# Banks and queue order of the k, u, gating and convolution stages of a two-layer diffusion trunk

### What does this kernel compute?

```python
def even_mixer(h, s0, w_in, ret_decay_exp, gmlp_ws, gmlp_b, w_out):       # layer 0
    q, k, v, g, u, z = jnp.split(h @ w_in, ...)
    ...
    o, s_fin = bidir_retention(qf, kf, vf, log_gamma, s0)                 # 4 heads, chunks of 128
    o = o * lax.rsqrt(jnp.mean(o * o, axis=-1, keepdims=True) + EPS)      # over 256 values of a head
    ret_out = silu(g) * o
    u = gelu(u); zf = layer_norm(gelu(z))
    gm_out = u * (einsum("gpq,bnqgc->bnpgc", gmlp_ws, zc) + gmlp_b)
    return concat([ret_out, gm_out]) @ w_out, s_fin

def odd_mixer(h, w_in, conv_w, w_out, rows):                              # layer 1
    bg, cg, hv = jnp.split(h @ w_in, 3, axis=-1)
    xc = cg * hv
    yc = w[0] * left(xc) + w[1] * xc + w[2] * right(xc)                   # conv3
    return (bg * yc) @ w_out

for i in range(2):                                                        # D_MODEL 1024, D_FF 4096
    sh1, sc1, g1, sh2, sc2, g2 = silu(cond) @ w_mod + b_mod
    x = x + g1 * mixer(rms_norm(x) * (1 + sc1) + sh1)
    x = x + g2 * (relu(hmod2 @ w1) ** 2) @ w2
```

### What was edited?

Three places. (1) k and u: the order of banks (`kbank`, a new `ubank`), ACT's copies of q mixed with those of k, DVE's turned keys ahead of the next copy, and other banks and places for the other half's statistics. (2) Gating: the last three states get banks of their own, the g units and the modulations others, `final_state(11)` moves up, and the root and the normalised output of pair m + 6 are made between the two token groups of unit m, on ACT and DVE, for six units in place of four on PE. (3) Convolution: ACT does the edges and the middle tap of channel tile m - 1 (`middle`) behind the bias column of tile m.

```diff
@@ -490,7 +490,7 @@
                 readers[b + i] = [ac.at("kf", m)]
         def u_unit(m):
-            b = 2 * ((m + 1) % 3)
+            b = ubank[m]
             standing("u", ("u", m), m, b)
             readers[b] = [ac.at("u", m)]
             readers[b + 1] = [ve.at("uB", m)]
@@ -506,10 +506,10 @@
         u_unit(0)
         turned(2)
         u_unit(1)
+        other_stats(0, 3)
         turned(3)
-        other_stats(0, 6)
         u_unit(2)
-        other_stats(1, 6)
+        other_stats(1, 1)
         u_unit(3)
         mm.mark("piece", ("in0", 0, IN0["u"]))
@@ -693,18 +693,18 @@
         out_T(7)
         g_unit(0, between=6)
         final_state(10)
+        final_state(11)
         out_T(8)
-        final_state(11)
         g_unit(1, between=7)
         out_T(9)
         g_unit(2, between=8)
         out_T(10)
-        out_stats(9)
+        g_unit(3, between=9)
         out_T(11)
-        g_unit(3, between=10)
-        out_stats(11)
+        g_unit(4, between=10)
+        g_unit(5, between=11)
         readers[7] = [ac.at("rln", 11)]
-        for m in range(4, 8):
+        for m in range(6, 8):
             g_unit(m)
         phase_end("gate", mm)
@@ -989,9 +989,10 @@
             act.wait_ge(*mm.at("q", m0 + 1, 1))
             for m in (m0, m0 + 1):
                 act.activation(qk[:, m, 0, 512:768], PS[4 + m // 2][:, m % 2 * 256:m % 2 * 256 + 256], AF.Copy).then_inc(*ac.up("qTB", m))
-            for m in (m0, m0 + 1):
-                act.wait_ge(*ve.at("qdT", m))
-                act.activation(qk[:, m, 0, 0:512], PS[m][:, :], AF.Copy).then_inc(*ac.up("qT", m))
+
+        def q_out(m):
+            act.wait_ge(*ve.at("qdT", m))
+            act.activation(qk[:, m, 0, 0:512], PS[m][:, :], AF.Copy).then_inc(*ac.up("qT", m))
         def k_out(m):
             b = kbank[m]
@@ -1033,25 +1034,29 @@
         def u_out(m):
             act.wait_ge(*mm.at("u", m, 0))
-            act.activation(uT[:, m, 0:512], PS[2 * ((m + 1) % 3)][:, :], AF.Copy).then_inc(*ac.up("u", m))
+            act.activation(uT[:, m, 0:512], PS[ubank[m]][:, :], AF.Copy).then_inc(*ac.up("u", m))
         act.wait_ge(*ve.at("kd"))
+        q_out(0)
+        q_out(1)
         k_out(0)
+        q_out(2)
+        q_out(3)
         k_out(1)
         k_out(2)
         k_turned(0)
         k_out(3)
         k_turned(1)
         u_out(0)
+        other_square(0)
         k_turned(2)
-        other_square(0)
         u_out(1)
+        other_rms(0, 3)
         k_turned(3)
-        other_rms(0, 6)
         other_square(1)
         u_out(2)
         other_h(0)
-        other_rms(1, 6)
+        other_rms(1, 1)
         u_out(3)
         other_h(1)
         for t in range(4):
@@ -1133,32 +1138,30 @@
         state_out(9)
-        def g_out(m):
+        def g_out(m, between=None):
             if m >= 2:
                 act.wait_ge(*ve.at("mix", m - 2))
             for gi in (1, 0):
                 a, b_, c = GRPS[gi]
                 act.wait_ge(*mm.at("g", m, gi))
                 act.activation(gtmp[:, m % 2, a:b_], PS[gbank[("g", m)][gi]][:, 0:b_ - a], AF.Tanh, scale=0.5).then_inc(*ac.up("tanh", m, gi))
+                if between is not None and gi == 1:
+                    o_rms(between)
         o_square(7)
-        o_rms(6)
-        g_out(0)
+        g_out(0, between=6)
         state_out(10)
+        state_out(11)
         o_square(8)
-        state_out(11)
-        o_rms(7)
-        g_out(1)
+        g_out(1, between=7)
         o_square(9)
-        o_rms(8)
-        g_out(2)
+        g_out(2, between=8)
         o_square(10)
-        o_rms(9)
+        g_out(3, between=9)
         o_square(11)
-        o_rms(10)
-        g_out(3)
-        o_rms(11)
-        for m in range(4, 8):
+        g_out(4, between=10)
+        g_out(5, between=11)
+        for m in range(6, 8):
             g_out(m)
         phase_end("gate", ac)
@@ -1201,8 +1204,24 @@
             act.wait_ge(*mm.at(part, m, 1))
             act.activation(wbias[1][:, 3 * m + j, :], PS[pbank[(part, m)] + 1][:, 256:258], AF.Copy).then_inc(*ac.up("bias", part, m))
+        def middle(m):
+            if m >= 2:
+                act.wait_ge(*ve.at("mix1", m - 2, 0))
+            rows = xcA[:, m % 2, :, :].rearrange("p (s r) n -> p s r n", s=2)
+            for gi in (1, 0):
+                a, b_, c = GRPS[gi]
+                nseg, n = SEGS[gi]
+                act.wait_ge(*ve.at("xc", m, gi))
+                if gi == 0:
+                    act.activation(rows[:, :, 1:4, 0], rows[:, :, 0:3, 64], AF.Copy, scale=colsT[:, 9:10]).then_inc(*ac.up("edge", m))
+                    act.activation(rows[:, :, 0:3, 65], rows[:, :, 1:4, 1], AF.Copy, scale=colsT[:, 9:10]).then_inc(*ac.up("edge", m))
+                act.activation(taps[:, m % 2, a:b_].rearrange("p (s n) -> p s n", s=nseg), xc[gi][:, m % 2, :, 1:n + 1], AF.Copy,
+                               scale=vecBT[:, 64 + m:65 + m]).then_inc(*ac.up("mid", m, gi))
+
         for m in range(8):
             column_bias(m, 0, "cg")
+            if m >= 1:
+                middle(m - 1)
             if m >= 2:
                 act.wait_ge(*ve.at("xc", m - 2, 0))
             act.wait_ge(*ac.at("bias", "cg", m))
@@ -1213,17 +1232,7 @@
                                ).then_inc(*ac.up("c", m, gi))
             column_bias(m, 1, "hv")
             column_bias(m, 2, "bg")
-            act.wait_ge(*ve.at("xc", m, 0))
-            rows = xcA[:, m % 2, :, :].rearrange("p (s r) n -> p s r n", s=2)
-            act.activation(rows[:, :, 1:4, 0], rows[:, :, 0:3, 64], AF.Copy, scale=colsT[:, 9:10]).then_inc(*ac.up("edge", m))
-            act.activation(rows[:, :, 0:3, 65], rows[:, :, 1:4, 1], AF.Copy, scale=colsT[:, 9:10]).then_inc(*ac.up("edge", m))
-            if m >= 2:
-                act.wait_ge(*ve.at("mix1", m - 2, 0))
-            for gi in (1, 0):
-                a, b_, c = GRPS[gi]
-                nseg, n = SEGS[gi]
-                act.activation(taps[:, m % 2, a:b_].rearrange("p (s n) -> p s n", s=nseg), xc[gi][:, m % 2, :, 1:n + 1], AF.Copy,
-                               scale=vecBT[:, 64 + m:65 + m]).then_inc(*ac.up("mid", m, gi))
+        middle(7)
         resid(3, 1, 1)
         mlp_up(1)
         for gi in range(2):
@@ -1374,7 +1383,7 @@
         def u_out(m):
             dve.wait_ge(*mm.at("u", m, 1))
-            dve.tensor_copy(uT[:, m, 512:768], PS[2 * ((m + 1) % 3) + 1][:, 0:256]).then_inc(*ve.up("uB", m))
+            dve.tensor_copy(uT[:, m, 512:768], PS[ubank[m] + 1][:, 0:256]).then_inc(*ve.up("uB", m))
         def other_k(t):
             dve.wait_ge(*mm.at("ko", t))
@@ -1385,11 +1394,12 @@
                               kdo[:, t, :].unsqueeze(2).broadcast_to([128, 4, 128]), OP.mult).then_inc(*ve.up("kso", t))
         dve.wait_ge(*ve.at("kd"))
-        for m in range(3):
-            k_out(m)
+        k_out(0)
+        k_out(1)
         k_turned(0)
+        k_out(2)
+        k_turned(1)
         k_out(3)
-        k_turned(1)
         u_out(0)
         k_turned(2)
         u_out(1)
@@ -1490,28 +1500,19 @@
         Sin_next_out(9)
-        def gate(m):
+        def gate(m, between=None):
             for gi in (1, 0):
                 a, b_, c = GRPS[gi]
                 dve.wait_ge(*ac.at("tanh", m, gi))
                 dve.scalar_tensor_tensor(gtmp[:, m % 2, a:b_], gtmp[:, m % 2, a:b_], 1.0, PS[gbank[("g", m)][gi]][:, 0:b_ - a], OP.add, OP.mult
                                          ).then_inc(*ve.up("gate", m, gi))
+                if between is not None and gi == 1:
+                    o_out(between)
             dve.wait_ge(*ve.at("gate", m, 0))
             dve.tensor_tensor(mixT[:, m, :], gtmp[:, m % 2, :], onorm[:, m, :], OP.mult).then_inc(*ve.up("mix", m))
-        o_out(6)
-        gate(0)
-        o_out(7)
-        gate(1)
-        o_out(8)
-        gate(2)
-        o_out(9)
-        o_out(10)
-        gate(3)
-        o_out(11)
-        modulation(*MODS_GATE[3], gbank[("mod",) + MODS_GATE[3]][0])
-        for m in range(4, 8):
-            gate(m)
+        for m in range(8):
+            gate(m, between=m + 6 if m < 6 else None)
             if m in MODS_GATE:
                 modulation(*MODS_GATE[m], gbank[("mod",) + MODS_GATE[m]][0])
         phase_end("gate", ve)
@@ -1678,7 +1679,8 @@
         return (ve if i in V_VECTOR else ac).at("v", i)
-    kbank = (6, 0, 2, 4)
+    kbank = (6, 4, 0, 2)
+    ubank = (4, 0, 2, 4)
     obank, vbank, gbank, pbank = {}, {}, {}, {}
     turns = []
@@ -1691,12 +1693,13 @@
         turns.append(("v", i))
         if i >= 3:
             turns.append(("St", i - 3))
-    turns += [("St", f) for f in (9, 10, 11)]
     for i, key in enumerate(turns):
         vbank[key] = i % 3
-    for m, banks in enumerate(((1, 4), (2, 0), (1, 4), (2, 0), (3, 4), (2, 0), (6, 7), (3, 4))):
+    for f, b in ((9, 0), (10, 2), (11, 0)):
+        vbank[("St", f)] = b
+    for m, banks in enumerate(((1, 4), (0, 2), (1, 4), (0, 2), (1, 4), (0, 2), (6, 5), (1, 4))):
```

(2 more changed lines are left out.)

### Where does the old version spend its time?

One profiled execution on the slowest core, in us unless ns is written; L12 is line 12 of the kernel. 1 busy time (PEld: TensorE's weight loads), 2 busy tenths in 40 slices (PEclk: granted clock), 3 DMA queues, 4 the chain that ended last, 5 costly groups with the idle time before them and its releaser, 6 DMA issues.

```text
span 671.9 us, 12269 instructions; the slowest of 8 cores (669.2 to 671.9 us)
## 1 busy us (share of the span) xinstructions
PE 627.6 (93%) x4207; PEld 373.6 (56%) x4207; DVE 369.8 (55%) x782; ACT 323.1 (48%) x571; POOL 45.2 (7%) x87
## 2 busy tenths in 40 slices
PE   0699899998799999999999999999999999999994
PEld 0245544565466656566565655566565655544584
DVE  0274452865464556667997103998857676412134
ACT  0746555566844478777121214333568777410011
POOL 1000001200010000000100000010000000000000
PEclk9989999999899999999999999999999999999998
DMA  8999997825379999795899999799974577640013
GB/s 222 160 172 211 222 178 121 151 100 115 90 124 170 169 169 172 140 164 105 136 166 167 173 168 175 137 159 171 167 143 79 111 115 137 104 85 1 0 60 130
DMA packets 18877, 93.04 MB, mean 138 GB/s; under 512 B 2432, under 2 KB 6912, under 8 KB 9216
## 3 DMA queue, kind: packets, MB, share of 16 engines
q0 software_dynamic: 11088, 78.78, 69.9%
q1 hardware_dynamic: 7728, 13.47, 6.2%
HBM read 164.73 MB, written 6.29 MB: 255 GB/s over the span
## 4 chain that ended last, share of the span: by engine, by line
PE 86%; DMA 4%; ACT 3%; issue 3%; DVE 3%; DVEq 0%; SPq 0%; POOL 0%; ACTq 0%; POOLq 0%
PE ps L718 52%; PE ps L377 16%; PE ps L900 12%; DMA ring<-l_w_mod 2%; PE ps L434 2%; DMA xT<-xin 2%; PE ps L457 1%; ACT L1120 1%; PE ps L453 1%; ACT sqo L1017 1%; DVE xT L1653 0%; PE ps L395 0%; PE ps L575 0%; PE ps L475 0%; DVE ksc L1359 0%
## 5 line engine op out<-in xcount | busy, mean ns | idle before, releaser
L718 PE MATMUL ps<-hT,ring 128*128 128x512 bf16 (+1 forms) x1408 | 231.7, 326 | 1.8 <-DVE tq L1586 1.6
L718 PEld LDWEIGHTS ps<-hT,ring 128*128 128x128 bf16 x1408 | 137.4, 98 | 91.9 <-issue 2.4
L1586 DVE TENSOR_TENSOR tq<-ps,rstd 128x256 f32<-128x256 f32 (+1 forms) x160 | 86.6, 554 | 62.2 <-ACT aT L1192 37.2
L1189 ACT ACTIVATE rl<-tq,wbias 128x256 f32<-128x256 f32 (+1 forms) x128 | 76.4, 606 | 27.0 <-DVE tq L1586 25.8
L718 PE MATMUL ps<-aT,ring 128*128 128x512 bf16 (+1 forms) x512 | 84.2, 326 | 0.0
L900 PE MATMUL ps<-aT,ring 128*128 128x512 bf16 (+1 forms) x512 | 83.9, 326 | 0.0
L1278 DVE SCALAR_TENSOR_TENSOR prod<-ring,scB 128x1024 bf16<-128x1024 bf16 x64 | 76.0, 1215 | 0.0
L1177 ACT ACTIVATE hT<-xT,Amod 128x256 bf16<-128x256 f32 (+1 forms) x48 | 26.8, 606 | 87.5 <-DVE xT L1550 87.5
L900 PEld LDWEIGHTS ps<-aT,ring 128*128 128x128 bf16 x512 | 50.1, 98 | 33.5
L718 PEld LDWEIGHTS ps<-aT,ring 128*128 128x128 bf16 x512 | 49.9, 98 | 32.3
L1550 DVE SCALAR_TENSOR_TENSOR xT<-ps,mod,xT 128x256 f32<-128x256 f32 (+1 forms) x48 | 28.5, 613 | 52.0 <-PE ps L718 52.0
(11 more groups left out here) (150 smaller groups left out, 654.5 us busy)
## 6 DMA issues: line engine op xcount, KB each, us to landing
ring<-l_ffn_w POOLq DMA_DIRECT2D x32, 1024.0 KB, 14.9
ring<-l_w_mod POOLq DMA_DIRECT2D x24, 1024.0 KB, 17.1
ring<-l_w_in POOLq DMA_DIRECT2D x14, 1024.0 KB, 19.0
xT<-xin SPq DMA_DIRECT2D x4, 768.0 KB, 11.4
ns<-Sfp SPq DMA_DIRECT2D x12, 256.0 KB, 3.1
ring<-l_w_out POOLq DMA_DIRECT2D x4, 768.0 KB, 12.7
xo<-xoth SPq DMA_DIRECT2D x2, 1024.0 KB, 18.8
ring<-l_w_out POOLq DMA_DIRECT2D x2, 1024.0 KB, 14.9
```

Source lines behind the costliest of these rows:

```text
L718: inst = pe.matmul(PS[b][:, 0:width], w[:, k, m * 128:(m + 1) * 128], rhs(k), start=(first and k == ks[0]), stop=(last and k == ks[-1]))
L1189: act.activation(rl[:, m % 2, a:b_], tq[m % 3][:, a:b_], AF.Relu, bias=wbias[2 * l][:, m, c:c + 1]).then_inc(*ac.up("relu", l, m, gi))
L1586: dve.tensor_tensor(out[:, a:b_], PS[b][:, 0:b_ - a], rstd[:, a:b_], OP.mult).then_inc(*ve.up(*sig, gi))
```

### How fast was the old version?

| | |
|---|---|
| its time, and its span | 673.0 us, 671.9 us |
| busy: PE, DVE, ACT | 627.6 us (93%), 369.8 (55%), 323.1 (48%) |
| chain that ended last | PE 86%, DMA 4%, ACT 3%, issue 3%, DVE 3% |
| k and u on PE | 59.68 to 89.13 us |
| first g matmul to first matmul of the output projection | 159.04 to 198.90 us |
| convolution's last hT matmul to first full use of mix1T | 472.29 to 477.99 us |

### What was expected?

The prediction took the matrix engine, busy for 93% of the span, to bound all three stages. From 673.0 us, - 3.4 (k and u), - 2 (gating) and - 0.6 (convolution) gave 667 us, range 663.5 to 670.5.

### Faster or slower?

The kernel needs nearly the same time, 0.47% less.

The changed kernel took 670.68 us against 673.35 us before, measured beside it; the ratio of their runs is 0.9953, with an interval of 0.9936 to 0.997, so it is about 3.2 us faster. That is 3.7 us above the 667 us predicted and just outside the range. Two of the six runs of the changed kernel were in a slower state of one die (690.66 and 767.57 us) and count in that median of 670.68, while the other four took 669.74 to 671.46 us.

What follows compares the result with a forecast made beforehand.

Steps and rivals of the forecast that it cites:

- k and u, forecast - 3.4 us: k and u stage: new banks and reordered copies clear nearly all matrix engine waits there; with the drains, -3.4 us.
- the second square: k and u stage: the wait on the square of the other half, where some 0.6 us was expected to remain.
- Gating, forecast - 2 us: Gating stage: most of the 6.6 us of removed waits is handed back to new waits, leaving -2 us.
- The three new waits: Gating: about 2.4 us on the state copy behind unit 0's Tanh, about 3 at bank 3, 2 at the output projection.
- 6.6 us of waits removed: Gating: old waits of 2.7 us on a gate, 3.0 on the roots and 0.9 on a normalised output.
- 1 to 2 of low clock: Gating: the reduced clock after the old waits costs 1 to 2 us more.
- 13 table loads in the stage in place of 9: Gating: alternating Tanh with the logarithm in six units raises ScalarE's loads from 9 to 13, 5.1 us more.
- Convolution, forecast - 0.6 us: Convolution: earlier bias column starts VectorE sooner on each column; the 1.0 us end wait loses about half, -0.6 us.
- no wait inside the loop: Convolution: the matrix engine has no wait inside the loop, only the 1.0 us one at its end.
- The strongest way to the other side: Gating: ScalarE's cycle alone sets the stage; four further loads (5.1 us) land whole with the bank 3 wait, 675 us.

### Why was the prediction wrong?

The change made the kernel faster because k and u lost their waits and the convolution lost one that nobody had counted, while gating got slower. The stretch of k and u fell from 29.45 us (29.3 to 29.5 over the cores) to 26.00 on every core, and with this part alone the kernel took 0.9952 of the time before, about 3.2 us less. With the convolution's part alone it was 0.9953, another 3.2, and with gating's part alone 1.0047, 3.2 us more. The forecast was a gain of 6.0 us, from 673.0 to 667; the ratio of 0.9953 is 3.2 us, and one part had the wrong sign.

- **k and u, forecast - 3.4 us with some 0.6 left on the second square: right.** The stretch fell by 3.45 us, with 0.5 us left on that square. Nothing took the lead back later: the stretch of the other half and the retention took 69.9 us before and after.
- **Gating, forecast - 2 us: wrong, and the step that failed is the sum of the new waits and what was written down from it.** The three new waits were placed rightly: on the copy of state 10 (forecast 2.4, measured 2.8 us), at bank 3, which the output of pair 9 holds (3, measured 4.0), and on the last gate at the output projection (2, measured 1.6). The forecast's own terms are 6.6 us of waits removed and 1 to 2 of low clock, against 7.4 of new waits: a gain of 0.2 to 1.2 us, not 2. And the waits of the stage came to 9.3 us, since two of the three were undersized and 0.9 us more stood on a root and on a modulation. On the slowest core 2.7 us more of waiting and 1.6 us less at the low clock (33.27 us of busy time against 31.67) made + 1.1 us. In the mean over the eight cores waiting rose by the same 2.7 us, but the clock gave back only 0.7, so the stretch is 2.05 us longer there (39.34 to 41.39); part of the small + 1.1 is luck of that core.
- **Why gating lost.** ScalarE's queue sets the pace. It needs 4.88 us for one pair's root and one unit of g, 2.56 of them table loads, while the matmuls of a unit take 3.3 to 3.7 us. It was busy without a pause for 15.0 us before (from the load at 169.53) and for 13.9 after (from 165.94), and the change gives it more: 13 table loads in the stage in place of 9, as was forecast, and 32.9 us of work in place of 27.2. With the four modulations made one unit later the 4.0 us wait at bank 3 disappeared, and TensorE then stood before one square sum after another for ScalarE's root, at 171.78, 176.66 and 181.54 us, 4.88 apart; idle time went only from 9.2 to 8.9 us in the mean, and the kernel took 668.4 to 669.4 us. With the root moved ahead of both Tanhs, which also saves ScalarE two loads, the wait on the state went from 2.8 to 0.4 us, the one at bank 3 from 4.0 to 6.0, and the time stayed, at 670.3: VectorE still normalised that output behind a gate. With both edits idle time fell to 7.1 us, the stretch to 38.65 in the mean, 0.7 below the kernel before, and the kernel to 667.3. So 2.1 of the 2.7 us of added waiting came from the order of the queues and two of the loads. What the other loads cost, and order and loads apart, was not separated.
- The Trainium skill, "ScalarE: Activation LUTs", section "Table sets: the hidden batching unit", says to batch activations by table set; the trace agrees in direction, since the change alternates Tanh with the logarithm in more units and has four more loads. The same page, section "What ACT_TABLE_LOAD costs", gives a load of about 1.283 us, which the rows show (1.28), and a drain of about 1.38 us with it, which they do not: the next activation starts 0.01 us behind the load (172.11 after 170.82 + 1.28), the load at 173.02 starts 0.01 us behind the activation before it (172.59 + 0.42), and the measurement decides.
- **Convolution, forecast - 0.6 us, "no wait inside the loop": wrong.** There was one, of 1.6 us on VectorE's scaled tile in the second channel tile, listed in the waits of the whole span. With the bias column earlier it fell to 0.24 us and the last one from 1.0 to 0.6: 1.73 us on the slowest core. On four of the eight cores the wait had also been followed by a lower clock, worth another 1.68 us; with the convolution part alone all eight cores take 83.44 us in place of 85.18 or 86.86. This unforeseen gain hid part of the error in gating, which is luck.
- **The base.** The spans of the two slowest cores also differ by 1.25 us ahead of k, where nothing was changed. The errors on that core: gating + 3.1, convolution - 1.1, start + 1.25, together 3.2 us. Its span fell by 3.0 us where 6.0 were forecast.

The strongest way to the other side, ScalarE's four further loads landing whole and the kernel at 675 us, did not come: the loads are 5.1 us, and the gating stage grew by 1.1 us on the slowest core and 2.05 in the mean. With the gating part alone the kernel took 676.2 us, but 0.6 us of that loss was the convolution's clock, on seven cores in place of four, and 0.55 stood in the last stretch.

### What carries over to other kernels?

When you list new waits for a stage, add them up and set them against the removed ones before you write the sign. Where an engine is busy back to back through a stage, count its cycle: waits of another engine on banks are then mostly the place where it meets that cycle, and freeing one bank moves the wait. When you move a step in one engine's queue, look at where the step that uses it stands in the next engine's queue. Read the list of waits for the whole span down to the last tenths, and ask of each whether the change touches it, also in stages that look bound by matmuls. Compare a stage over all cores, not on the two slowest alone: here the waits agreed between cores to within 1.1 us, while TensorE's busy time for the same matmuls, which the clock stretches, differed by up to 2.7.

### What did the runs show of the hardware that was not expected?

The same wait of 1.57 us, in the same stage of the same run, left the granted clock at 1.00 on four cores and brought it to 0.66 to 0.69 in a 5 us window at or behind it on the other four, for 86.86 us in place of 85.18. The other kernels agree: with the k and u part alone, which keeps the wait, four of eight cores have the longer stretch, with the gating part alone seven of eight, and of the forty cores of the five kernels in which the wait is 0.2 us none has. The Trainium skill, "TensorE: Matmul & The Clock Gate", section "What's actually happening", lists two states of the clock, 1.2 and 2.4 GHz; a mean of 0.66 fits a window that is partly at the lower one. What decides between the cores stays open.

Stretches with no such idle time repeat to a few hundredths of a microsecond over cores and kernels (210.14 to 210.16 us for the output projection and first MLP), so differences of 0.1 us can be read there from one profile.
